# The squared-ReLU MLP's activations transposed by VectorE in 32-partition blocks instead of by TensorE

**Trace summary.** The page is one execution under the profiler, slowest core; times in us unless marked ns, Lnnn a source line. Parts: engine busy times, 40 slices in busy tenths (PEclk is TensorE's granted clock), DMA queues, the critical chain, the costliest instruction groups (busy, mean ns, idle before and its releaser), DMA issues.

```text
span 2237.6 us, 26038 instructions
## 1 busy us (share of the span) xinstructions
PE 2177.0 (97%) x10080; PEld 1805.1 (81%) x10080; DVE 1679.1 (75%) x1801; ACT 980.4 (44%) x1330; POOL 33.5 (1%) x53
## 2 busy tenths in 40 slices
PE   6999999999999999999999999999999999999997
PEld 6887888877888888888887787777888888888886
DVE  6899988887997797888786888676664555464557
ACT  1135544546433443443443655546433534343541
POOL 0001000000000000000000000000000000000000
PEclk9899999999999999999999999999999999999999
DMA  9989888877999999999986543366666666666673
GB/s 362 384 324 347 320 321 304 297 254 255 362 366 324 348 372 325 329 382 354 324 297 200 191 146 127 111 210 198 226 218 218 213 230 203 216 218 224 219 233 113
DMA packets 262591, 596.41 MB, mean 267 GB/s; under 512 B 13426, under 2 KB 14788, under 8 KB 262468
## 3 DMA queue, kind: packets, MB, share of 16 engines
q1 hardware_dynamic: 254800, 579.45, 74.0%
q10 hardware_dynamic: 7668, 15.30, 2.2%
HBM read 592.60 MB, written 2.10 MB: 266 GB/s over the span
## 4 chain that ended last, share of the span: by engine, by line
PE 88%; DVE 9%; issue 1%; ACT 1%; DMA 1%; ACTq 0%; DVEq 0%; POOL 0%; SPq 0%; POOLq 0%
PE pair L1641 25%; PE pair L1643 25%; PE pair L1642 25%; DVE acc L877 3%; DVE w_lo L862 2%; PE turn L1535 1%; PE pair L1899 1%; PE pair L1901 1%; PE pair L1900 1%; PE pair L1661 1%; PE pair L1663 1%; PE pair L1662 1%; PE turn L1970 1%; PE turn L1951 1%; ACT work L638 1%
## 5 line engine op out<-in xcount | busy, mean ns | idle before, releaser
L862 DVE TENSOR_TENSOR w_lo<-raw,w_hi 128x1024 fp32r<-128x1024 f32 x712 | 852.2, 1220 | 238.1 <-ACT w_hi L505 232.4
L505 ACT ACTIVATE w_hi<-raw 128x1024 fp32r<-128x1024 f32 x712 | 727.1, 1058 | 624.4 <-PE pair L1643 298.1
L1641 PE MATMUL pair<-w_hi,h_hi 128*128 128x512 f32 x1456 | 580.9, 399 | 1.5 <-DVE w_lo L862 0.7
L1643 PE MATMUL pair<-w_hi,h_lo 128*128 128x512 f32 x1456 | 568.0, 390 | 0.0
L1642 PE MATMUL pair<-w_lo,h_hi 128*128 128x512 f32 x1456 | 567.0, 389 | 0.0
L1641 PE MATMUL pair<-w_hi,f_hi 128*128 128x512 f32 x1056 | 413.9, 392 | 0.1
L1643 PE MATMUL pair<-w_hi,f_lo 128*128 128x512 f32 x1056 | 411.1, 389 | 0.0
L1642 PE MATMUL pair<-w_lo,f_hi 128*128 128x512 f32 x1056 | 410.8, 389 | 0.0
L890 DVE SCALAR_TENSOR_TENSOR acc<-ada_w,cvec,acc 128x1024 f32<-128x1024 f32 x300 | 383.7, 1279 | 1.8 <-DVE x L1248 0.9
L1643 PEld LDWEIGHTS pair<-w_hi,h_lo 128*128 128x128 f32 x1456 | 273.2, 188 | 58.3
L1641 PEld LDWEIGHTS pair<-w_hi,h_hi 128*128 128x128 f32 x1456 | 273.5, 188 | 57.8 <-issue 2.3
(11 more groups left out here) (186 smaller groups left out, 1643.0 us busy)
## 6 DMA issues: line engine op xcount, KB each, us to landing
ada_w<-in_w_ada_dram SPq DMA_DIRECT2D x320, 512.0 KB, 6.1
raw<-in_w_up_dram SPq DMA_DIRECT2D x128, 1024.0 KB, 5.8
raw<-in_w_down_dram SPq DMA_DIRECT2D x128, 1024.0 KB, 5.2
raw<-in_a_w_qkv_dram SPq DMA_DIRECT2D x48, 1024.0 KB, 7.3
ada_f<-in_w_ada_dram SPq DMA_DIRECT2D x44, 512.0 KB, 11.5
raw<-in_b_w_qkv_dram SPq DMA_DIRECT2D x20, 1024.0 KB, 5.1
raw<-in_a_w_o_dram SPq DMA_DIRECT2D x16, 1024.0 KB, 6.9
raw<-in_b_w_o_dram SPq DMA_DIRECT2D x16, 1024.0 KB, 5.1
```

The lines of the kernel that those rows point to most:

```text
L505: act.activation(w_hi[:, (b.n * SUB + n) % SPLITS], raw[:, slot, k:k + 2], ACT.Copy).then_inc(hi_ready, 1)
L862: dve.tensor_tensor(w_lo[:, slot, k:k + 2], raw[:, slot, k:k + 2], w_hi[:, (b.n * SUB + n) % SPLITS].bitcast(F32), ALU.subtract).then_inc( ...
L1641: pe.matmul(o, hi[:, kt, at], w[:, k], start=kt == 0, stop=False)
L1643: mm = pe.matmul(o, lo[:, kt, at], w[:, k], start=False, stop=kt == KT - 1)
```

**Old kernel.**

| | us |
|---|---|
| Median of three runs (2237.4 to 2239.04) | 2238.28 |
| The profiled execution's own time | 2239.4 |
| Its span | 2237.6 |
| TensorE busy | 2177.0 (97%) |
| VectorE busy | 1679.1 (75%) |
| ScalarE busy | 980.4 (44%) |

**Computes.**

```python
def squared_relu_mlp(h, w_up, w_down):          # h (1, 256, 2048), w_up (2048, 8192), w_down (8192, 2048)
    return jnp.square(jax.nn.relu(h @ w_up)) @ w_down

for i in range(DEPTH):                          # DEPTH = 2
    mod = (c_act @ w_ada[i] + b_ada[i])[:, None, :]
    sh_a, sc_a, g_a, sh_m, sc_m, g_m = jnp.split(mod, N_MOD, axis=-1)
    ...                                         # the token mixer and its layer norm
    h = x * (1.0 + sc_m) + sh_m
    y = squared_relu_mlp(h, w_up[i], w_down[i])
    x = layer_norm(ALPHA * x + (1.0 + g_m) * y, ln_mlp_g[i], ln_mlp_b[i])
```

**Patch.** In both MLPs the eight TensorE transposes of a chunk are gone. VectorE makes the transposed relu in `RR` by sixteen block transposes: each reads 32 partitions (a quarter of the tokens of each half) and writes 32 partitions (a quarter of the hidden columns), 256 elements per partition, and turns each 32x32 square. Eight stand behind VectorE's split of subtile 2 of the next block, after a wait for the relu, and eight behind the split of subtile 3. ScalarE takes its relu after its split 2 instead of 1, squares from SBUF behind its split 5 instead of from PSUM behind split 4, and VectorE makes the low part behind split 5 instead of 4.

```diff
+ON_CHIP = (0, 1)
...
-T0_B = T0_FIRST + 16 + 4 * QUARTERS
+T0_B = T0_FIRST + 16 + (0 if 0 in ON_CHIP else 4 * QUARTERS)
...
+        def by_feature(rows, c):
+
+            return rows.rearrange("p (t m c e) -> p c t m e", t=NT, m=4, c=4)[:, c]
+
+        def by_token(rows, a):
+
+            return rows.rearrange("p (m t a q) -> p a t m q", m=4, t=NT, a=4)[:, a]
...
+            def up_square_there(j):
+
+                def run():
+                    st.turned.n += 1
+                    act.wait_ge(up_moved, st.turned.n)
+                    wait(act, f_ready, st.up.at())
+                    act.activation(SQ.rearrange("p t n -> p (t n)"), up_rows(RR), ACT.Square)
+                    act.activation(f_hi[:, 4 * j:4 * j + 4], chunk(RR), ACT.Square).then_inc(up_hi_ready, 1)
+                    st.up.n += 1
+                return run
...
+                    if layer in ON_CHIP:
+                        if i < 4:
+                            hk[5] = up_square_there(i)
+                        block_(before=up_relu if i < 4 else None, hooks=hk, at=2)
+                        continue
...
+            def up_turn_half(first):
+
+                for i in range(first, first + 8):
+                    a, c = i // 4, i % 4
+                    ins = dve.transpose(by_token(rows32(up_rows(RR), c), a), by_feature(rows32(up_rows(R), a), c))
+                return ins
+
+            def up_turn_across(b, pp):
+
+                dve.wait_ge(evacuated, b + 3)
+                up_turn_half(0)
+
+            def up_turn_rest():
+
+                up_turn_half(8).then_inc(up_moved, 1)
+
+            def up_rest(j):
+
+                def run():
+                    st.turned.n += 1
+                    dve.wait_ge(up_hi_ready, st.turned.n)
+                    dve.tensor_tensor(f_lo[:, 4 * j:4 * j + 4], chunk(SQ), f_hi[:, 4 * j:4 * j + 4].bitcast(F32),
+                                      ALU.subtract).then_inc(f_ready, 1)
+                return run
...
+                    if layer in ON_CHIP and i < 4:
+                        hooks[3] = up_turn_rest
+                        block_(before=up_turn_across, later=(5, up_rest(i)), ada=mlp_pieces(b, halves), hooks=hooks)
+                        continue
...
+            def chunk_left():
+                st.up.n += 1
+
...
-                        hooks[1] = turn_up_count
+                        hooks[1] = chunk_left if layer in ON_CHIP else turn_up_count
```

More of the change, by code:

```diff
@@ L137, in __init__ @@
         self.up = Count()
+        self.turned = Count()
         self.bc = [0, 0]
@@ L205, in trunk, with up_rows, rows32 @@
         R, RR, SQ = work[:, 0], work[:, 1], work[:, 2]
+        def up_rows(tile):
+            return tile.rearrange("p t n -> p (t n)")
+        def by_feature(rows, c):
+            return rows.rearrange("p (t m c e) -> p c t m e", t=NT, m=4, c=4)[:, c]
+        def by_token(rows, a):
+            return rows.rearrange("p (m t a q) -> p a t m q", m=4, t=NT, a=4)[:, a]
+        def rows32(tile, i):
+            return tile[32 * i:32 * i + 32]
         flat = y.rearrange("p t d -> p (t d)")
@@ L309, in trunk @@
         kv_bias_arrived = sem("kv_bias_arrived")
+        up_blocks = sem("up_blocks")
+        up_moved = sem("up_moved")
+        up_hi_ready = sem("up_hi_ready")
         def bank(c):
@@ L970, in block_ @@
                         beside(SUB * st.block.n + n)
-                    if later and n == 4:
-                        later()
+                    if later and n == later[0]:
+                        later[1]()
                     if hooks and n in hooks:
@@ L1407, in mlp @@
                         hooks[7] = affine(site, b)
+                    if layer in ON_CHIP and i < 4:
+                        hooks[3] = up_turn_rest
+                        block_(before=up_turn_across, later=(5, up_rest(i)), ada=mlp_pieces(b, halves), hooks=hooks)
+                        continue
                     block_(before=(down_last if last else down_add)(i - 4) if i >= 4 else None,
-                           later=up_lo(i) if i < 4 else None, ada=mlp_pieces(b, halves), hooks=hooks)
+                           later=(4, up_lo(i)) if i < 4 else None, ada=mlp_pieces(b, halves), hooks=hooks)
             mlp(0, 1, 0)
```

**Estimate beforehand.** TensorE bounds both MLPs, but with the transposes VectorE falls short in the first. Terms -14 + 30 + 5 - 14 = +7 us, plus some 3 us for reductions and uneven lead, gave 2248 us, range 2222 to 2285.

**After the run.** The kernel now needs 2.0% more time.

The changed kernel took 2283.32 us (median of three runs, 2282.55 to 2284.96) against 2238.28: a ratio of 1.0202, with a 95% interval of 1.0183 to 1.022. It is slower by 45 us.

A forecast was written before the change was run, and what follows sets the result against it.

The forecast's parts named there:

- the price of a VectorE transpose: Both MLPs: 256 elements per partition recorded at 425 ns, starts 0.345 us apart, 5.5 us per chunk of sixteen.
- VectorE's lead: First MLP: a lead of up to three subtiles carries each quarter's first up block; only the other three lose time.
- TensorE is freed of 28 us: Both MLPs: 32 times eight TensorE transposes go, about 0.88 us each eight, 14 us per MLP, all on the path.
- An up block needs 2.5 us more of VectorE than TensorE gives: First MLP: VectorE needs 24.3 us, TensorE 21.8; twelve blocks lose 2.5 us each, 30 us.
- The first MLP's sum: First MLP: -14 for transposes gone, +30 for up blocks, +5 for the first quarter's affine operations.
- The second MLP gains 14 us: Second MLP: VectorE, busy 110 us of a stretch, has room for the transposes, so about 14 us is gained.
- The rival: First MLP: transposes starting every 0.25 us, 4 us a chunk; most of 28 us arrives, about 2222 us; faster 0.28.
- The 5 us for the affine operations: First MLP, first quarter: VectorE's affine operations add about 5 us.
- the 3 us for the reductions and an uneven lead: The modulation's reductions and an uneven lead of VectorE add some 3 us to the sum.

**Why the prediction was wrong.**

The forecast was slower, 2248 us in a range of 2222 to 2285; the direction held and 2283.3 us lay just inside the range, but the change measured, 45 us, is four and a half times the 10 us forecast. One term of the sum was mis-sized, the price of a VectorE transpose, and one allowance, VectorE's lead, was too large.

The main cause of the 45 us: in the first MLP VectorE has not the time for sixteen more operations a chunk (the output of one up block). It worked 18.8 us of an up block in which TensorE needs 21.8; the transposes take 7.2 us, so 26.0 us are needed, and up blocks that took 22.7 us took 24.7 to 26.2 us in the second quarter, with VectorE busy nearly throughout. That it is VectorE's time was shown from both sides. With the transposes added to the kernel before, and nothing reading them, that MLP became 54.8 us longer, where the change had made it 56.1 us longer. With four transposes of 128 partitions instead of sixteen of 32 (without the move between partition quarters), 1.5 us a chunk, it gained 14.5 us instead.

| start of first relu to start of last down addition (one profiled execution), us | first MLP | second MLP | whole kernel (median) |
|---|---|---|---|
| before | 678.2 | 670.9 | 2238.3 |
| the change | 734.2 | 661.1 | 2283.3 |
| kernel before, transposes added, unread | 732.9 | 670.9 | 2292.2 |
| change, modulation tiles not loaded in the first MLP | 729.4 | 661.1 | 2279.3 |
| change, only 8 columns of them computed there | 687.8 | 661.1 | 2239.0 |
| both of these | 668.3 | 661.1 | 2217.9 |
| change, transposes stay in their partition quarter | 711.0 | 656.3 | 2254.5 |
| change, transposes of 32 elements | 673.1 | 656.3 | 2217.1 |
| change, 4 transposes of 128 partitions | 663.6 | 656.3 | 2209.9 |

Point by point:

- TensorE is freed of 28 us (eight transposes and the slower restart, 0.88 us a chunk): right. With the four cheap transposes the kernel gained 28.4 us by the medians, and each MLP 14.5 or 14.6 by the profiles.
- A transpose of 256 elements costs 0.345 us: wrong, and this is the step that failed. The recorded duration was foreseen (425 ns in the row used, 436 measured). What failed is the assumption that one starts 0.08 us before the record ahead ends. It starts 0.012 us after it, so that the step is 0.448 us and a chunk 7.2 us instead of 5.5. The order of the transposes did that: each wrote another partition quarter than the one ahead. With every transpose writing the quarter that it read, they started 0.35 us apart on average (0.33 inside a quarter, 0.40 at a change of quarter), and the kernel took 2254.5 us. That is 29 us of the 35 between the forecast and the measured time. The Trainium skill, VectorE: DVE Perf Modes, section Two Vector instructions with no wait between them, says that an instruction is held until all earlier ones have finished when its input or output starts in another quarter of partitions than the last one's; this case's traces agree: at a change of quarter a transpose started only when the one ahead had ended, 0.40 or 0.45 us behind its start, and 0.33 us behind it without a change.
- An up block needs 2.5 us more of VectorE than TensorE gives: right in kind. With the measured price it is 26.0 - 21.8 = 4.2 us for twelve blocks, 50 us instead of 30.
- VectorE's lead carries the first up block of each quarter: wrong, and the second step that failed. From the first relu of a quarter to its second took 23.8, 26.2, 25.3 and 25.2 us, where it took 21.8, 21.8, 21.8 and 23.5 with the four cheap transposes: 2.9 us lost on average, 12 us in all, for which the forecast had 3 us together with the reductions. With the 0.35 us transposes it still took 22.1 to 24.9.
- The first MLP's sum, -14 (TensorE's transposes gone) + 30 (up blocks short of VectorE) + 5 (affine operations that VectorE does in the first quarter) = +21 us: with the two measured terms it is -14 + 50 + 5 + 12 = +53 us (an estimate), beside 56.1 measured. The 5 us for the affine operations and the 3 us for the reductions and an uneven lead were not measured by themselves.
- The second MLP gains 14 us: it gained 9.8. The split behind the second eight transposes ended 0.1 us too late for TensorE's fifth subtile, and an up block took 22.07 instead of 21.76 us. With transposes in the same quarter this wait was gone and the gain 14.6 us.
- The rival, that transposes are cheap enough (0.25 us) for most of the 28 us: its condition wasn't met, but its price was right. At 0.21 us apart (32 elements each) the kernel took 2217.1 us.

A second limit was hidden behind the first, and the prediction didn't have it. Modulation loads wait for buffers that VectorE frees behind the transposes, and the MLP's weights stand behind those loads in the queue. In the changed kernel this cost little: without the loads it took 2279.3 us, 4 us less. With VectorE's work on those tiles cut to 8 columns it cost 21 us (2239.0 against 2217.9 without the loads).

TensorE's granted clock was also lower: 0.96 in 560 to 740 us and 0.98 over the whole first MLP, where it was 1.00 before. After one pause of 3 us matmuls started 0.43 us apart for some 3 us instead of 0.227, the lower of the clock's two levels (1.2 GHz for 2.4). No run takes this away by itself, so its share of the 56 us stays open; 0.02 of 734 us, some 15 us of matmuls, is about the most that it can have been (an estimate). What speaks against much of it is that VectorE was busy for 307 of the 316 us of the up blocks: TensorE would have waited for it at full clock too.

**What to carry to other kernels.**

Read an engine's room stage by stage: the same 7 us of transposes a chunk were nearly hidden where VectorE was 110 us busy of 180, and made the MLP 56 us longer where it was busy for 158. Before moving work to an engine with idle time, count the longest run of its program behind which something urgent stands, and price each instruction from start to start, for the partitions and the order that it will have: here a transpose on 32 partitions cost as much as one on 128, and an order that changed the partition quarter each time cost 0.448 us a transpose instead of 0.35. When load is taken off, look for the limit behind it: here buffers freed late held up a queue that also carried the weights.

**What the runs showed of the hardware.**

- A VectorE transpose of 32x32 squares in float32 cost 1.04 ns an element per partition and 0.18 us beside (0.448 us apart for 256 elements, 0.214 for 32, each writing another quarter than the last). The Trainium skill, Vector Engine (DVE) Microarchitecture Reference, section 3.8, says that a transpose sustains one element per cycle per lane; the 1.04 ns an element fit that if a cycle is as long, and no run here shows a cycle of VectorE.
- Transposes of 32 partitions that write another partition quarter than the one ahead started 0.448 us apart, also where a transpose moved nothing between quarters; with one change of quarter among eight they started 0.35 us apart on average, 0.33 inside a quarter and 0.40 at the change. Two of 128 partitions started 0.36 us apart.
- A transpose of 128 partitions was recorded at 0.42 us on average and one of 32, in the changed kernel, at 0.436, each with 256 elements per partition: a quarter of the partitions took as long as all.
